# Expert quanta placed in the later heads of HGRN in place of mixing and attention

**Profile.** How to read it: one execution, slowest core, us unless ns; L and a number is a source line. 1 busy time by engine, 2 the same in 40 slices (tenths; PEclk the granted TensorE clock), 3 DMA queues, 4 the chain that set the end, 5 groups by cost and what they waited for, 6 DMA issues and landing times. The chain is left out here.

```text
span 5216.5 us, 51986 instructions
## 1 busy us (share of the span) xinstructions
PE 4269.0 (82%) x19476; PEld 2614.8 (50%) x19476; DVE 2548.0 (49%) x6173; ACT 665.6 (13%) x1420; POOL 2248.2 (43%) x2052
## 2 busy tenths in 40 slices
PE   8988987778989787899989887899998856666667
PEld 7866866655546465555446465555556522000000
DVE  2522026777533466744543367745553368445420
ACT  0112011112100111121210011122220000000000
POOL 0000001126655322377665322356665434777765
PEclk8989998889989887899999888899999976566689
DMA  4311434358889754689889855578889967999998
GB/s 144 109 44 38 153 131 140 120 173 280 324 323 366 294 200 172 219 322 328 308 318 371 316 200 201 203 277 306 311 300 341 351 209 251 388 408 405 408 384 348
DMA packets 370761, 1367.54 MB, mean 262 GB/s; under 512 B 41296, under 2 KB 45648, under 8 KB 363600
## 3 DMA queue, kind: packets, MB, share of 16 engines
q0 software_dynamic: 294912, 1073.87, 56.0%
q1 hardware_dynamic: 74448, 286.15, 15.2%
q10 hardware_dynamic: 1152, 4.19, 0.2%
HBM read 1359.85 MB, written 4.19 MB: 261 GB/s over the span
## 5 line engine op out<-in xcount | busy, mean ns | idle before, releaser
L434 PE MATMUL PS<-ARENA 128*128 128x256 f32 (+7 forms) x15184 | 3500.2, 467 | 853.8 <-DMA ARENA<-in_v,ARENA 429.7
L434 PEld LDWEIGHTS PS<-ARENA 128*128 128x128 f32 (+3 forms) x15184 | 2077.0, 179 | 2140.0 <-DMA ARENA<-in_v,ARENA 993.8
L1558 POOL DMA_INDIRECT ARENA<-in_u,ARENA x1024 | 1162.2, 1135 | 2469.3 <-DVE ARENA L1064 1353.1
L1064 DVE CUSTOM_DVE_ANT_0 ARENA<-ARENA 128x1024 f32<-128x1024 f32 x1024 | 1224.7, 1219 | 348.0 <-DMA ARENA<-in_u,ARENA 347.2
L1568 POOL DMA_INDIRECT ARENA<-in_v,ARENA x1024 | 1085.7, 1060 | 480.4 <-issue 264.8
L800 ACT ACTIVATE ARENA<-PS 128x256 f32<-128x256 f32 (+6 forms) x608 | 261.2, 442 | 2793.5 <-PE PS L434 2790.0
L1458 DVE TENSOR_REDUCE ARENA<-PS 128x1 f32<-128x144 f32 (+7 forms) x128 | 99.2, 775 | 633.7 <-PE PS L434 633.4
L1341 DVE SCALAR_TENSOR_TENSOR ARENA<-ARENA,PS 128x128 f32<-128x128 f32 x192 | 66.5, 346 | 304.6 <-PE PS L434 303.5
L434 PE MATMUL PS<-ARENA,ckvn 128*128 128x128 f32 (+1 forms) x1536 | 200.7, 279 | 9.9 <-ACT ARENA L959 9.2
L434 PE MATMUL PS<-krT,ARENA 64*128 64x512 f32 (+3 forms) x448 | 197.0, 520 | 0.0
L434 PE MATMUL PS<-ckvn,ARENA 128*128 128x512 f32 (+2 forms) x512 | 180.3, 473 | 7.0 <-ACT ARENA L800 5.9
(11 more groups left out here) (147 smaller groups left out, 1949.7 us busy)
## 6 DMA issues: line engine op xcount, KB each, us to landing
ARENA<-in_whg SPq DMA_DIRECT2D x144, 512.0 KB, 3.6
ARENA<-in_wmix SPq DMA_DIRECT2D x96, 512.0 KB, 5.8
ARENA<-in_wmix SPq DMA_DIRECT2D x32, 1024.0 KB, 6.2
ARENA<-in_wpq SPq DMA_DIRECT2D x64, 512.0 KB
ARENA<-in_wh SPq DMA_DIRECT2D x64, 448.0 KB, 4.9
ARENA<-in_wout SPq DMA_DIRECT2D x8, 2048.0 KB, 10.9
ARENA<-in_u,ARENA POOLq DMA_INDIRECT x1024, 6.6
ARENA<-in_v,ARENA POOLq DMA_INDIRECT x1024, 6.6
```

The costliest lines, as they stand in the source:

```text
L434: return pe.matmul(out, lhsT, rhs, start=start, stop=stop, skip_group_check=True)
L1064: dve.tensor_tensor_reduce(UR[slot], UR[slot], HB2[B // NB % 2][:, B % NB, :], 1.0, 0.0, ALU.mult, ALU.add, GA[B % 2][:, k:k + 1]).then_in ...
L1558: pool.indirect_dma_start(UR[n % NU], None, a["u"], bass.IndirectOffsetOnAxis(ap=EIDX2[part % 2][:, B % NB, k:k + 1], axis=0)).then_inc(go ...
```

**Starting point.**

| | before |
|---|---|
| time, median of 3 | 5222.87 us (5220.88 to 5225.14) |
| profiled execution | 5218.27 us, span 5216.5 us |
| TensorE busy | 4269.0 us (82%) |
| VectorE busy | 2548.0 us (49%), of it 1224.7 in 1024 dots of U (L1064) |
| GpSimd busy | 2248.2 us (43%), gathers of U and V |
| first state update of the first and the last head, HGRN, no ranking, no quanta (part 0) | 91.7 and 254.0 us |
| the same, part 1 (quanta of U alone) | 744.1 and 1056.0 us |
| the same, part 2 (U and V) | 1792.0 and 2120.9 us |
| mean DMA rate | 262 GB/s |

**Computes.**

```python
proj = h @ w_in[l]
hq, hf, hi, hg, cq, ckv, kr, ga, gb = jnp.split(proj, offsets, axis=-1)
ya = hgrn2_branch(hq, hf, hi, hg, ...) @ w_proj_hgrn[l]
yb = mla_branch(cq, ckv, kr, ...) @ w_proj_mla[l]
mixed = (jax.nn.sigmoid(ga) * ya + jax.nn.sigmoid(gb) * yb) @ w_out[l]
h = layer_norm(ALPHA * h + mixed, ln1_gain[l], ln1_bias[l])
# peer_ffn(h): rank 128 x 128 product keys per head, then for each token its 128 experts
u = jnp.take(u_table, eb, axis=0)
a = jnp.einsum('tkd,td->tk', u, xb)
act = jax.nn.gelu(a) * gb
vv = jnp.take(v_table, eb, axis=0)
out = jnp.einsum('tk,tkd->td', act, vv)
h = layer_norm(ALPHA * h + ffn, ln2_gain[l], ln2_bias[l])
```

**Change tried.** Three rows of QUOTA change; in HGRN the quanta are also pushed later: none in the first fifth of the stage, then 1.25 times as fast. Each part still holds 256 quanta. Part 1 has 84 in HGRN in place of 44, 116 in attention in place of 140 and 32 in mixing in place of 48. Part 2 has 64 in HGRN in place of 44, and 26 in mixing in place of 46. Part 3 has 64 in HGRN, 26 in mixing in place of 44, and 10 in norm in place of 12.

```diff
-QUOTA = {1: (44, 10, 140, 48, 14), 2: (44, 10, 142, 46, 14), 3: (44, 10, 146, 44, 12), 4: (48,)}
+QUOTA = {1: (84, 10, 116, 32, 14), 2: (64, 10, 142, 26, 14), 3: (64, 10, 146, 26, 10), 4: (48,)}
 SPARE = 12
...
     n = 0 if stage == "rank" else STAGES.index(stage)
+    if stage == "hgrn":
+        x = max(0.0, 1.25 * x - 0.25)
     return TOK * (part - 1) - SPARE + sum(QUOTA[part][:n]) + int(x * QUOTA[part][n])
```

**Estimate beforehand.** VectorE's added dots stand in HGRN's chain, while V products leave mixing, where TensorE and the DMA were full: +78 - 58 = +20 us. Forecast 5242 us, with 5195 to 5280 holding it 8 times in 10; slower 0.55.

**Effect.** New time over old: 1.0055, so slower.

The changed kernel takes 5245.9 us (median of 17 runs) and the kernel before, in the same series, 5218.27 (17 runs): a ratio of 1.0055, 95% interval 1.0039 to 1.0071, slower by 28 us and clear of noise, if small. The profiled execution of the changed kernel took 5254.1 us, with a span of 5252.3.

A forecast was written before the change was run, and what follows sets the result against it.

The forecast's parts named there:

- -58 for mixing and norm: Mixing of parts 1 to 3 gives back 56 us and norm of part 3 some 2.
- HGRN pays for the dots: HGRN of parts 1 to 3: more dots at 1.2 us each, partly hidden; +34 us in part 1, +22 in each other.
- the 2 us a head: HGRN of parts 2 and 3: V products add about 2 us a head, less what heads 0 and 1 lose.
- Part of the dots' time is hidden under VectorE's waits: HGRN heads: of 9 us more a head in part 1, 4 to 5 hidden; of 5.5 in the others, 3.
- Mixing gives back: Mixing of parts 1, 2 and 3: losing 16, 20 and 18 quanta gives back 22, 20 and 14 us, or 56.
- one price for every quantum of a stage: Mixing of parts 1, 2 and 3: a quantum costs 1.2, 0.9 and 0.7 us.
- I take 0: Attention of part 1: loses 40 early U-only quanta, gains 16 reading both; slower late pace relieves the DMA; net 0 us.
- The other way: Dots mostly fit under VectorE's waits: HGRN costs 40 us, mixing gives back 75, 5190 us; faster by over 0.2% had 0.25.

**Why the forecast of a slower kernel came true, and which of its steps failed.**

The forecast was 5242 us, 20 above the time before; measured were 5245.9 against 5218.27, ratio 1.0055 (1.0039 to 1.0071), 28 us. What makes the changed kernel slower is above all attention of part 3, which the forecast took at 0: with the same 146 quanta it grew from 553.3 to 587.1 us. With two quanta of part 3 moved from HGRN back to mixing it took 553.7 again, and the whole kernel 5221.39 us, ratio 1.0005 (0.9984 to 1.0026). That the forecast came within 4 us is in part luck. Its two large terms were +78 us for HGRN and -58 for mixing and norm; in one execution of each kernel they were +95 and -69. The term at 0, attention, was +6.0, -18.6 and +33.8 us in parts 1, 2 and 3, and part 0, which the change doesn't touch, differed by -11.6.

- **HGRN pays for the dots, forecast +78 us.** The three stretches from the first state update of HGRN to the first row maximum of attention grew by 36.4, 28.8 and 30.0 us, 95 in all. The mechanism was right: with the dots of HGRN cut to 64 of 1024 columns, in both kernels, part 1 grew by 8.9 in place of 36.4 us, and the change turned from a cost of 28 us into a gain of 32 (5126.9 against 5158.64). The size was right in part 1, forecast at 34, though its own numbers (9 us less 4 to 5, for six heads) make 24 to 30. It was off in parts 2 and 3, forecast at 22 each. There the cut left 17.1 and 19.2 us, so what V products and gathers bring with them is more than the 2 us a head that were set against a saving in the first heads. They weren't told apart.
- **Part of the dots' time is hidden under VectorE's waits.** The forecast hid 4 to 5 of some 9 us a head in part 1, and 3 of 5.5 in the others. Cutting a dot short took 1.0 us of work from VectorE, and the stretch gave back 0.66 us in part 1 and 0.46 in part 2. So a third was hidden in part 1 and a half in part 2. The first-to-last window of HGRN in part 1 says the same: VectorE's work grew by 36 us, the window by 30, and its waits for TensorE fell only from 89.9 to 83.6 us.
- **Mixing gives back, forecast -56 us.** The eight steps of parts 1 to 3 stand 138.1, 132.7 and 132.7 us apart in place of 169.7, 158.1 and 149.1: 73 us in seven steps, and 37.5 and 28.6 for mixing with norm in parts 1 and 2. In part 3 only 2.9 us of it were left at the end of the kernel, as the stretch behind mixing took 13.5 us more in this execution. The step that failed is one price for every quantum of a stage, 1.2 to 0.7 us (by which the three terms are 19, 18 and 13 us, and not 22, 20 and 14). Seven steps hold seven eighths of the quanta, so those taken away were worth 31.6 / 14 = 2.3 us each in part 1, 1.5 in part 2 and 1.0 in part 3, and those left in part 1 cost 17.3 / 28 = 0.6. The last is near TensorE's own time: with 32 quanta in place of 48 it was busy 157.98 us of 160, its wait for V was 0.3 us and its V products took 0.53 us a quantum. Before, something else set the pace: with V products of 32 columns in place of 512 in mixing alone, the steps of part 1 still stood 164.5 us apart, and TensorE waited 25.6 us for V. The DMA engines, at a share of 0.91, are the likely limit. An estimate from the same numbers: the two gathers of 0.5 MB of a quantum, at the 345 GB/s of this stage, take 3.0 us. That it is the DMA engines, and not GpSimd's turn to ask for gathers, wasn't tested. The Trainium skill, "DMA: Bandwidth & Descriptors", section "Issuing engines are not separate DMA queues", has transfers started by different engines share the same 16 DMA engines. The trace agrees: in mixing the gathers of GpSimd and the weights of SyncE together ran them at 345 GB/s.
- **"I take 0" for attention.** This step failed. It looked at part 1 alone (+6.0 us), as the quotas of attention in parts 2 and 3 are unchanged. But moving quanta to an earlier stage shifts which quanta stand in the later ones. Where V starts on a new half block of 64 tokens, TensorE lets five quanta pass and then works off six tokens at once. GpSimd has six buffers for V and asks for all gathers, of U and of V, in one order; when the six are full it stands still, and both streams with it. TensorE takes quanta at the quarters of an item of attention. In part 3 before, five quarters lay between its last V product and the burst, 17.5 to 18.4 us; in the changed kernel six, 22.4 to 25.9 us. GpSimd was then held for 16.5, 13.5 and 10.6 us at the three places (44.2 us in all over the stage, 11.7 before). At the first, the DMA share was 0.09 for 10 us, and after the burst TensorE starved for V and its granted clock fell to 0.50 (1.2 GHz). The items around the three places took 15.2, 15.8 and 7.5 us more. With the start shifted by two quanta the pauses were five quarters again, GpSimd waited 12.7 us in all and the clock of the stage was 0.98 in place of 0.94. The two kernels with the shifted start (full and short dots) took 587.1 and 590.1 us there; the six others took 553.3 to 556.2. That the pause and not the place of the burst in the item does it is read from part 2 of the changed kernel, where a burst at the same quarter of an item came after 14.5 us and held GpSimd for 1.1; no run separates them in part 3. Attention of part 2 became 18.6 us shorter, with 142 quanta as before; its bursts moved too, but why it gained is open.
- **What the sum hides.** HGRN's 95 us are not cancelled by the 69 that mixing and norm gave back; they cancel in parts 1 and 2 (65 against 66) and not in part 3 (30 against 3). With the row of part 3 as before and the rest of the change in place the kernel took 5213.44 us, ratio 0.9996 (0.9974 to 1.0017): the changes to parts 1 and 2, with the late placing, are worth nothing that can be measured.
- **The other way, 5190 us.** It had HGRN cost only 40 us and mixing fall to TensorE's own time and give back 75. Mixing did both, 73 us in its steps, but HGRN cost 95.

Open is a part of the late placing: alone, with the old quotas, it cost 22 us (5232.81 against 5210.4), of which the three HGRN stretches show 7.6 and attention of part 1 5 to 9. The two changes to the quotas of parts 1 and 2 must then have gained about as much, and no run has them without it.

**What to carry to other kernels.**

Work moved between stages of an interleaved stream shifts all that follows it: list the stream's own events (block ends, pauses, bursts), see where they fall in the stages whose quota stays, as well as in those it changes, and count how long each pause becomes there against the buffers that must last through it. Cut the disputed work short in both kernels, not in one: the difference of the differences prices it. Where two limits stand close, as DMA and TensorE in mixing, taking one away proves little about the price of a quantum until the other is read, and the average price of a quantum is not the price of the last ones.

**What the runs showed of the hardware that was not expected.**

A pause in one engine's use of a ring of six buffers cost 15.2, 15.8 and 7.5 us at three places, through a chain over three engines: V slots full, GpSimd held for 16.5, 13.5 and 10.6 us and with it also the U gathers behind in its order, at the first place a DMA share of 0.09 for 10 us, then TensorE at 1.74 us in 5 and its clock at 0.50. With pauses of 17.5 to 18.4 us in place of 22.4 to 25.9, GpSimd was held for 5 us or less at a time.

TensorE's V products are cheap where nothing waits. In mixing of part 1 of the changed kernel, the two products of a quantum, 512 columns each with 32 columns of weights, took 0.53 us together (16.0 us for 30 quanta), and the 28 quanta of seven steps added 17.3 us (138.1 against the 120.8 of part 0), 0.6 us each.
